# A hybrid decoder layer on one core: the first expert quad written out, two sums moved, and dense weights rotating over seven ring slots

### What does this kernel compute?

```python
mod = (silu(c) @ w_ada + b_ada)                      # six vectors: sh1, sc1, gt1, sh2, sc2, gt2
h = rmsnorm(x, norm1) * (1 + sc1) + sh1
da_q, da_k, da_v, ml_qk, ml_v, ml_o, ml_if, g_a, g_m = split(h @ w_in)
y_a = diff_attention(da_q, da_k, da_v)               # 4 heads
y_m = rmsnorm(sigmoid(ml_o) * mlstm(silu(conv(ml_qk)), ml_v, ml_if), mlstm_norm)
merged = sigmoid(g_a) * (y_a @ w_br_a) + sigmoid(g_m) * (y_m @ w_br_m)
x = x + gt1 * (merged @ w_out)
h2 = rmsnorm(x, norm2) * (1 + sc2) + sh2
# 4 groups of 8 experts, best group, best two experts in it
for gi in range(4):
    hid = silu(h2 @ w_e1[gi]) * (h2 @ w_e3[gi]) * gate[:, gi]
    y += hid @ w_e2[gi]
return rmsnorm(x + gt2 * y, norm_f)
```

### Which lines change?

It does five things. Dense and ada units rotate over seven ring slots (8, 9, 0 to 4) in place of ten. Ring slots 5, 6 and 7 go to expert units as soon as their blocks are spent, so that seven expert units are issued between dense ones (`EARLY`), from the seventh dense or ada unit on; before, there were six, from the fourteenth on. VectorE's last two sums of the second gate vector stand behind the low parts of the attention output (`y_low`) and no longer ahead of them. The last transposes of x stand behind the first of four parts of the router logits, before behind the third. And the first quad is written out on TensorE, ScalarE and VectorE: its sigmoid comes ahead of the gathers' evacuations for the second quad, its hidden values are transposed into the up bank, and its down products come ahead of the second half of that gather; its second up product (w3) now follows a transpose and the gate rows. The hunk that adds the semaphore `gates_t` to the list of names is left out here.

```diff
--- before.py
+++ after.py
@@ -122,17 +122,17 @@
     kind, k = UNITS[n]
     if kind == "mod":
         return MOD_HOME[k]
-    return k if kind == "block" else (RING - 2 + n - NFIRST) % RING
-
-
-LAST = [place(n) for n in range(NPRE - RING, NPRE)]
-RELEASES = [(SPARE, None), (X_HOME, "mod"), (ATT, "mixed"), (XN_HOME, "aT3"), (LAST[0], "sum15"),
-            (LAST[1], "sum16"), (LAST[2], "bra1"), (LAST[3], "bra3"), (LAST[4], "brm1"), (MQK, "brm3"), (LAST[5], "brm3")]
-RELEASES += [(QKT, "merged"), (LAST[6], "wo0"), (LAST[7], "wo1"), (hi_slot("wo1"), "wo1"), (LAST[8], "wo2"),
-             (hi_slot("wo2"), "wo2"), (LAST[9], "wo3"), (hi_slot("wo3"), "wo3"), (SLOTS - 1, "wo3"),
-             (HT, "lg"), (LATE, "x2n")]
+    return k if kind == "block" else TURNING[(n - NFIRST) % len(TURNING)]
+
+
+TURNING = (8, 9, 0, 1, 2, 3, 4)
+LAST = [place(n) for n in range(NPRE - len(TURNING), NPRE)]
+RELEASES = [(SPARE, None), (X_HOME, "mod"), (5, "k5"), (6, "k6"), (7, "v1"), (ATT, "mixed"), (XN_HOME, "aT3"),
+            (LAST[0], "bra3"), (LAST[1], "brm1"), (MQK, "brm3"), (LAST[2], "brm3"), (QKT, "merged"), (LAST[3], "wo0"),
+            (LAST[4], "wo1"), (hi_slot("wo1"), "wo1"), (LAST[5], "wo2"), (hi_slot("wo2"), "wo2"), (LAST[6], "wo3"),
+            (hi_slot("wo3"), "wo3"), (SLOTS - 1, "wo3"), (HT, "lg"), (LATE, "x2n")]
 ORDER = [i for i, _ in RELEASES]
-EARLY = {NFIRST + 13: (0, 1), NFIRST + 17: (2,), NFIRST + 25: (3,), NFIRST + 36: (4, 5)}
+EARLY = {NFIRST + 6: (0, 1), NFIRST + 8: (2, 3), NFIRST + 10: (4,), NFIRST + 17: (5,), NFIRST + 25: (6,)}
 assert len(set(ORDER)) == XSLOTS
 
 BANK, TURN, HELD = {}, {}, [0] * 8
@@ -448,6 +448,9 @@
 
                 job = RELEASES[m][1]
                 if job is None:
+                    return
+                if job[0] == "k":
+                    sp.wait_ge(s["k_done"], int(job[1:]) + 1)
                     return
                 if job == "mod":
                     sp.wait_ge(s["mod1"], MOD_HOME.index(X_HOME) + 1)
@@ -805,11 +808,12 @@
 
             gather_half(0, 0, 1)
             gather_half(0, 1, 2, pb("g1"))
-            with act.Fori(0, NQ // 2 - 1) as i:
-                for b in range(2):
-                    quad(i * 2 + b, b)
-            quad(NQ - 2, 0)
-            quad(NQ - 1, 1, True)
+            act.wait_ge(used, UP_UNITS)
+            act.activation(sig, up_bank[:, 0:F], ACT.Sigmoid).then_inc(s["sig_r"], 1)
+            gather_half(1, 0, 3)
+            gather_half(1, 1, 4)
+            for q in range(1, NQ):
+                quad(q, q % 2, q == NQ - 1)
             act.wait_ge(s["flag_r"], 1)
             over = act.value_load(flag[0:1, 0:1], min_val=0, max_val=1)
             with act.If(over > 0):
@@ -1106,9 +1110,6 @@
                 view = osig[:, tt, :].rearrange("p (h n) -> p h n", h=4)
                 dve.tensor_tensor(view, view, S("r3", 8)[:, 4 * tt:4 * tt + 4].unsqueeze(2).to_broadcast([P, 4, P]),
                                   ALU.mult).then_inc(s["hn_r"], 1)
-            sums_of(5, 2)
-            sums_of(5, 3)
-            columns(S("G2", KD), 5).then_inc(s["gate_c"], 1)
 
             def y_low(name, i):
 
@@ -1130,6 +1131,9 @@
 
             y_low("a", 0)
             y_low("a", 1)
+            sums_of(5, 2)
+            sums_of(5, 3)
+            columns(S("G2", KD), 5).then_inc(s["gate_c"], 1)
             gated_a(0)
             gated_a(1)
             y_low("m", 0)
@@ -1302,13 +1306,34 @@
                 if not final:
                     ins.then_inc(s["o_dve"], 1)
 
+            def swiglu(it, last=False):
+
+                dve.wait_ge(s["sig_r"], it + 1)
+                dve.tensor_tensor(act_a, up_bank[:, 0:F], sig, ALU.mult).then_inc(s["moe_chain"], 1)
+                dve.wait_ge(s["moe_chain"], it * MC + (2 if last else 3))
+                dve.tensor_tensor(hid, up_bank[:, F:2 * F], act_a, ALU.mult).then_inc(s["hid_done"], 1)
+
+            def gated_outs(it):
+
+                for c in range(2):
+                    dve.wait_ge(used, it * QU + UP_UNITS + 2 * c + 2)
+                    sl = slice(512 * c, 512 * c + 512)
+                    ins = dve.tensor_tensor(outs2[:, sl], out_banks[c][:], gt2b[:, sl], ALU.mult)
+                return ins
+
             dve.wait_ge(s["pt_full"], 1)
             dve.tensor_copy(ptg[:, 0].rearrange("p t n -> p (t n)"), token_bank[:, 0:T]).then_inc(s["pt_evac"], 1)
+            one_hot(slice(QUAD, 2 * QUAD), 0, 2)
             spread(gt2b, 2, (1,))
-            with dve.Fori(0, NQ // 2 - 1) as i:
-                for b in range(2):
-                    quad(i * 2 + b, i * 2 + b, b, i * 2 + b)
-            quad(NQ - 2, NQ - 2, 0, NQ - 2)
+            swiglu(0)
+            dve.wait_ge(s["pt_full"], 2)
+            dve.tensor_copy(hidT.rearrange("p f n -> p (f n)"), up_bank[:, 0:T]).then_inc(s["hT_evac"], 1)
+            gated_outs(0).then_inc(s["o_dve"], 1)
+            dve.wait_ge(s["gates_t"], 1)
+            dve.wait_ge(s["scat"], 1)
+            dve.tensor_copy(ptg[:, 1].rearrange("p t n -> p (t n)"), token_bank[:, 0:T]).then_inc(s["pt_evac"], 1)
+            for q in range(1, NQ - 1):
+                quad(q, q, q % 2, q)
             dve.wait_ge(s["flag_r"], 1)
             over = dve.value_load(flag[0:1, 0:1], min_val=0, max_val=1)
             with dve.If(over > 0):
@@ -1694,10 +1719,12 @@
                                         start=(k == 0 and tt == 0), stop=(k == KD - 1), skip_group_check=True)
                 return ins
 
-            for i in range(3):
+            pe.wait_ge(*free("x2T0"))
+            logits((0, 1))
+            turn_x(3)
+            for i in (1, 2):
                 pe.wait_ge(*free(f"x2T{i}"))
                 logits((2 * i, 2 * i + 1))
-            turn_x(3)
             pe.wait_ge(*free("x2T3"))
             filled(logits((6, 7)), "lg")
 
@@ -1738,14 +1765,24 @@
                                         pone[:, tt].rearrange("p a n -> p (a n)"), start=(tt == 0), stop=(tt == TT - 1))
                 ins.then_inc(s["g_full"], 1)
 
+            def turn_gates():
+
+                for tt in range(TT):
+                    ins = pe.transpose(token_bank[:, tt * P:(tt + 1) * P], pgate[:, tt].rearrange("p a n -> p (a n)"), ident)
+                return ins
+
+            def turn_hidden(target):
+
+                for f in range(2):
+                    ins = pe.transpose(target[:, f * P:(f + 1) * P], hid[:, f * P:(f + 1) * P], ident)
+                return ins
+
             def turn(with_hidden, with_gates=True):
 
-                for tt in range(TT if with_gates else 0):
-                    ins = pe.transpose(token_bank[:, tt * P:(tt + 1) * P], pgate[:, tt].rearrange("p a n -> p (a n)"), ident)
+                if with_gates:
+                    ins = turn_gates()
                 if with_hidden:
-                    for f in range(2):
-                        ins = pe.transpose(token_bank[:, T + f * P:T + (f + 1) * P],
-                                           hid[:, f * P:(f + 1) * P], ident)
+                    ins = turn_hidden(token_bank[:, T:2 * T])
                 ins.then_inc(s["pt_full"], 1)
 
             def arrived(w, e, r, j):
@@ -1785,29 +1822,43 @@
                             if f == 1 and e % 2 == 1:
                                 ins.then_inc(used, 1)
 
+            def first_quad():
+
+                pe.wait_ge(s["g_evac"], 1)
+                pe.wait_ge(s["hid_done"], 1)
+                up("w1", 0, 0, 0)
+                pe.wait_ge(s["pg_ready"], 1)
+                turn(False)
+                gate_rows(2, 1)
+                up("w3", 0, 0, 0)
+                pe.wait_ge(s["pt_evac"], 2)
+                pe.wait_ge(s["pg_ready"], 2)
+                gather(0)
+                pe.wait_ge(s["hid_done"], 2)
+                turn_hidden(up_bank[:, 0:T]).then_inc(s["pt_full"], 1)
+                pe.wait_ge(s["hT_evac"], 1)
+                pe.wait_ge(*free("gt2b1"))
+                down(0, 0)
+                pe.wait_ge(s["g_evac"], 3)
+                gather(1)
+                pe.wait_ge(s["g_evac"], 4)
+                turn_gates().then_inc(s["gates_t"], 1)
+
             def quad(r, j, last=False, final=False):
                 it, b = r * LOOP + j, j % 2
-                first = isinstance(r, int) and r + j == 0
-                pe.wait_ge(s["g_evac"], 1 if first else it * 2 + 2)
+                pe.wait_ge(s["g_evac"], it * 2 + 2)
                 pe.wait_ge(s["hid_done"], it + 1)
                 up("w1", r, j, b)
-                if first:
-                    up("w3", r, j, b)
-                    pe.wait_ge(s["pg_ready"], 1)
-                    turn(False)
-                    gate_rows(2, 1)
                 pe.wait_ge(s["pt_evac"], it + 2)
                 if not last:
                     pe.wait_ge(s["pg_ready"], it + 2)
                     gather(0)
-                if not first:
-                    pe.wait_ge(s["o_dve"], it + 1)
-                    scatter(1 - b, False).then_inc(s["scat"], 1)
```

(12 more changed lines are left out.)

### Where does the old version spend its time?

The page is one execution under the profiler, slowest core; times in us unless marked ns, Lnnn a source line. Parts: engine busy times, 40 slices in busy tenths (PEclk is TensorE's granted clock), DMA queues, the critical chain, the costliest instruction groups (busy, mean ns, idle before and its releaser), DMA issues.

```text
span 446.3 us, 8095 instructions
## 1 busy us (share of the span) xinstructions
PE 386.6 (87%) x3348; PEld 302.4 (68%) x3348; DVE 190.4 (43%) x403; ACT 177.9 (40%) x330; POOL 156.5 (35%) x125
## 2 busy tenths in 40 slices
PE   6899999999999978999999569898898694683883
PEld 6789999899999978999957526363554261451340
DVE  3998367889957783373242120303021103001014
ACT  3667757795477581343443212130313020030023
POOL 0798898789684584877000000000000000000000
PEclk9999999999999998999969869999999899698798
DMA  8999998758999993998885979999999999999962
GB/s 332 422 420 421 419 420 358 291 182 321 421 421 368 377 321 130 398 389 350 333 343 211 423 289 425 423 419 420 419 421 423 420 419 422 420 421 419 420 285 95
DMA packets 23224, 163.23 MB, mean 366 GB/s; under 512 B 2577, under 2 KB 2705, under 8 KB 4369
## 3 DMA queue, kind: packets, MB, share of 16 engines
q1 hardware_dynamic: 23184, 162.68, 89.7%
HBM read 161.62 MB, written 1.05 MB: 364 GB/s over the span
## 4 chain that ended last, share of the span: by engine, by line
PE 71%; DMA 15%; DVE 6%; SPq 3%; ACT 3%; issue 1%; DVEq 0%
PE bank L1417 25%; PE bank L1771 10%; DMA home<-in_e 6%; DMA mqk<-in_e 6%; PE cs_b L1782 5%; PE bank L1737 5%; PE bank L1461 5%; PE bank L1726 4%; SPq L445 3%; PE bank L1466 2%; DMA ring<-in_rest 2%; PE bank L1708 1%; PE cs_b L1417 1%; PE bank L1664 1%; DVE ring L926 1%
## 5 line engine op out<-in xcount | busy, mean ns | idle before, releaser
L519 POOL TENSOR_TENSOR ring_r<-ring,his_r 128x512 fp32r<-128x512 f32 x120 | 156.2, 1336 | 41.0 <-ACT his_r L542 40.9
L795 ACT ACTIVATE raw<-bank,sm 128x128 f32<-128x128 f32 x60 | 22.5, 455 | 125.4 <-PE bank L1737 125.4
L542 ACT ACTIVATE his_r<-ring 128x2048 fp32r<-128x2048 f32 (+1 forms) x32 | 57.6, 1801 | 15.0 <-DMA ring<-in_rest 8.3
L1287 DVE TENSOR_TENSOR tmp<-bank,tmp 128x256 f32<-128x256 f32 x8 | 3.4, 425 | 126.6 <-ACT tmp L804 126.6
L1771 PE MATMUL bank<-ring,raw 128*32 128x256 f32 x448 | 44.2, 404 | 7.3 <-DMA mqk<-in_e 7.3
L1417 PE MATMUL bank<-his_r 128*128 128x256 f32 x288 | 41.3, 286 | 0.0
L926 DVE CUSTOM_DVE_ANT_0 ring<-ring,cs_b 128x1024 f32<-128x1024 f32 x32 | 37.7, 1215 | 0.8 <-DMA ring<-in_rest 0.5
L1417 PEld LDWEIGHTS bank<-his_r 128*128 128x128 f32 x288 | 36.8, 191 | 1.5 <-issue 1.4
L1737 PEld LDWEIGHTS bank<-const,gm 128*128 128x128 f32 x240 | 29.9, 200 | 9.4 <-issue 7.3
L1771 PE MATMUL bank<-his,raw 128*32 128x256 f32 x208 | 25.7, 434 | 11.9 <-DMA late<-in_e 8.1
L1771 PEld LDWEIGHTS bank<-ring,raw 128*32 128x32 f32 x448 | 22.5, 116 | 19.9 <-issue 11.8
(11 more groups left out here) (344 smaller groups left out, 759.8 us busy)
## 6 DMA issues: line engine op xcount, KB each, us to landing
ring<-in_e SPq DMA_DIRECT2D x44, 1024.0 KB, 22.2
ring<-in_rest SPq DMA_DIRECT2D x40, 1024.0 KB, 10.4
his<-in_e SPq DMA_DIRECT2D x16, 1024.0 KB, 21.2
home<-in_e SPq DMA_DIRECT2D x10, 1024.0 KB, 21.3
ring<-in_block SPq DMA_DIRECT2D x8, 768.0 KB, 21.2
free_unit<-in_e SPq DMA_DIRECT2D x5, 1024.0 KB, 18.4
o_att<-in_e SPq DMA_DIRECT2D x5, 1024.0 KB, 19.9
mqk<-in_e SPq DMA_DIRECT2D x4, 1024.0 KB, 16.7
```

What stands on the lines that cost most here:

```text
L519: pool.tensor_tensor(ring_r[:, slot_of(n), sl], ring[:, slot_of(n), sl], hi(d)[:, sl].bitcast(F32), ALU.subtract).then_inc(s["w_lo"], 1)
L542: act.activation(hi(d)[:, 0:WIDTH[d]], ring[:, slot_of(n), 0:WIDTH[d]], ACT.Copy).then_inc(s["w_hi"], 1)
L795: ins = act.activation(xg[:, b, k, :], source[:, j * P:(j + 1) * P], ACT.Identity, bias=S("B2", KD)[:, k:k + 1], scale=S("A2", KD)[:, k:k ...
```

### How long did it take before?

| | before |
|---|---|
| median of 3 runs | 447.94 us |
| the profiled execution | 448.08 us, span 446.3 us |
| TensorE busy | 386.6 us (87%) |
| VectorE busy | 190.4 us (43%) |
| ScalarE busy | 177.9 us (40%) |
| GpSimd busy | 156.5 us (35%) |
| DMA | 163.23 MB, mean 366 GB/s |
| mean granted TensorE clock | 0.946 |

### Did it help?

Slower: a run takes 2.6% more time than it did.

| | before | after |
|---|---|---|
| median | 447.56 us (4 runs, 447.18 to 448.19) | 458.65 us (4 runs, 457.97 to 462.55) |
| ratio after / before | | 1.0264 (95% interval 1.0205 to 1.0323) |
| span of the profiled execution | 446.3 us | 456.7 us |
| first up product of the first quad starts | 237.91 us | 251.68 us |
| last expert unit has landed | 424.14 us | 434.57 us |

The kernel became slower by 11.1 us. Two differences of rows hold nearly all of it. The first quad starts 13.8 us later. From that start to the landing of the last unit it takes 182.9 us, before 186.2 us, so 3.3 us come back. That is the 10.4 us by which the span grew.

A forecast was written before the change was run, and what follows sets the result against it. The weight stream was taken to bound the kernel from about 268 us, its end following TensorE's arrival at the first quad. Sum: 447.9 - 2.6 - 0.6 + 8 = 452.7, stated as 451.8 us, range 441 to 457.

The forecast's parts named there:

- the direction: Whole kernel: slower by over 0.2%, chance 0.68; faster by over 0.2% had 0.25, within 0.2% had 0.07.
- the early expert units gain nothing by themselves: Before the first quad: 22 expert units fill every free slot anyway, so prefetching three units earlier gains nothing by itself.
- the written-out quad closes a hole of 2.6 us in the weight stream: First quad: with the sigmoid ahead of the second gather, down units are freed some 10 us sooner, saving 2.6 us.
- moving two sums behind the low parts is worth 4.4 us of TensorE's idle time: Dense stage, wait before 169.27 us: moving the two sums, taken alone, gives back 4.4 us of TensorE idle time.
- the transposes ahead of the logits hide 0.6 us: Router logits: moving the last transposes of x ahead of them hides one copy of 0.6 us.
- seven slots make TensorE 8 us late: Dense stage: the seven-slot ring delays loads, low parts end near 177 us, and TensorE reaches the first quad 8 us late.
- both places it named: Dense stage: a unit landing near 114 us stops TensorE about 3.6 us; another lands near 165 instead of 153.78 us.
- The case in which loads over seven slots still come in time: Dense stage, strongest opposite case: the 4.4 us come back too and the kernel ends at 440.5 us.

### Why the prediction had the direction right and the size wrong

**The main cause.** Rotating the dense units over seven ring slots instead of ten, with the three slots given to early expert loads, costs 19 to 20 us: put alone into the kernel before, it took 466.32 us against 446.94 us (19.4 us more), and taken out of the changed kernel, which then took 438.55 us, it gave 20.1 us back. All the other parts of the change together gained 8.4 us (446.94 to 438.55). The units came late because their loads waited for slots. From 125 to 130 us the DMA engines moved 5 GB/s in the changed kernel and 428 GB/s before, and from 99 us until the loads issued at 101.57 us, which lead to the first late landing, they stood still. No run moved the ring without the early expert loads. But in the changed kernel no expert load was issued among the four that end in the late landing at 114.95 us, nor from 129.49 us to the one at 142.13 us, nor from 145.7 us to the one at 173.35 us.

**That the early expert units gain nothing by themselves: right.** The prediction held that all 22 slots are full before the first quad in any case, so that the end follows the time at which TensorE gets there. With the written-out quad the last unit landed 182.9 us behind the first up product with ten slots and with seven. With the old quad it was 186.2 us with ten slots and 184.0 us with seven. The traces put most of that difference down to the clock and not to loading: the down products, which free the slots, began 23.3 and 21.2 us behind the first up product, and 16 matmuls ahead of them took 3.67 and 2.04 us.

**That the written-out quad closes a hole of 2.6 us in the weight stream: right in kind, and smaller than forecast.** The DMA share of the 20 us concerned rose from 0.87 to 1.01. From the first up product to the last landing it takes 3.3 us less than before, but with seven slots and the old quad it already took 2.2 us less, at a DMA share of 0.98. So with seven slots 1.1 us is left for the written-out quad (184.0 to 182.9). Put alone into the kernel before, it gave 1.7 us (446.94 to 445.25).

**That moving two sums behind the low parts is worth 4.4 us of TensorE's idle time: right, with ten slots.** TensorE went on at 164.8 instead of 169.4 us, and because it had hardly stopped, it also kept its clock, which made the next 48 matmuls 1.5 us shorter. With seven slots the low parts are held up by the late unit's split and by the high parts. There the wait was 6.4 us with the sums moved and 10.8 us without, so the move again saved 4.4 us, but out of a longer wait.

**That the transposes ahead of the logits hide 0.6 us: seen at its place, and lost again right behind it.** With ten slots, from the end of the last residual's product to the eight matmuls that load the residual into the output banks, it took 5.38 us with the move (214.12 to 219.50 us) and 6.12 us without (220.18 to 226.30 us). Those eight matmuls then took 6.38 and 5.78 us, at a granted clock of 0.56 and 0.61. So up to the gate rows behind the routing hardly anything was left: 12.55 against 12.69 us.

**That seven slots make TensorE 8 us late: the step that failed.** The prediction put the low parts of the attention output at 177 us; they let TensorE go on at 184.4 us. The mechanism was right at both places it named, except that TensorE stood at the first one for the second output gate and not for the copies for attention, which stand behind the same split. At that place, the second gate projection's unit waits for a sum and the next unit is the fourth transfer in line: it landed at 114.95 us (forecast 114), and TensorE stopped for 4.8 us (forecast 3.6). At the last one, a unit waits for the second merge gate: it landed at 173.35 us (forecast 165). What failed is the term of 8 us, the delay that the late units add up to: the low parts came 15.2 us later than before (184.4 for 169.3). Three things between the two places had been left out:

- After the first stop the granted clock fell. The next attention products took about twice as long, and the gate projection after them 7.11 us instead of 5.71. A stop of 4.8 us became a delay of 7.4 us (114.95 to 122.35 us at the start of that projection).
- A third late split stood in between. The unit for the second merge gate landed at 142.1 us, and the squares of the attention output stand behind its split on ScalarE. Their normalization frees the PSUM bank that the first merge gate's product takes, so TensorE stood again, and that product started at 148.73 us instead of 137.20. The prediction followed the transfers and two engines' queues there, but not that bank.
- The delays feed themselves. With seven slots a unit is issued when a later matmul is done, and each stop of TensorE makes that matmul later still. The issue of the transfer that set the last stop became free at 163.07 us instead of 142.94, so 20.1 us later, and it landed 19.6 us later (173.35 for 153.76), where the forecast had 11.2 us (165 for 153.78).

With the ring cost at 12.4 us gross (8 plus the 4.4 of the sums, which it had counted in), the forecast was 7 to 8 us short of the measured 19.4 to 20.1. The other terms came out within 1 us of their sum: 7.6 us were forecast for quad, logits and sums, and 8.4 us were measured. That is partly luck, as the quad gave 1.7 us for 2.6, and the sums and logits gave 6.7 us (445.25 to 438.55) for 5.0, some 1.5 us of it by the clock. The case in which loads over seven slots still come in time had been put at 440.5 us (its terms add up to 440.3). It did not come about with seven slots, and with ten the kernel took 438.55 us.

**What turns a late load into a stop.** With seven slots kept and only the order of ScalarE's work changed, so that six splits stand behind small work that is ready earlier, the kernel took 444.03 us, 14.6 us below the changed kernel. So most of the cost is not that weights come too late for their own products. It is that ScalarE works in program order, and a split that waits for its DMA holds up gates, squares and copies that TensorE needs sooner. The rest, 6.7 us at the first up product, stays with the seven slots: the low parts of two units are late for their matmuls by 3.9 us together, and sums on VectorE wait for their units.

The Trainium skill, page "Perfetto Trace Analysis", section "Optimization Strategy", says that the same gap repeating on the engine that should be saturated can mean too few buffers for the next tile. Here several gaps, not one that repeats, came in with three slots fewer and went when they were back (14.9 us of waits, 0.2 us with ten slots), so the trace agrees that slots were short. The run with ScalarE reordered adds that 14.6 of the 20.1 us came back with the three slots still missing.

### What carries over to other kernels?

Before a ring is made shorter, list for each transfer the event that frees its slot, and set it against the time at which the first work behind it in any engine's program is needed, not against the time at which its own matmul needs it. In an engine that works in order, what waits for a DMA belongs behind the small work that is already ready. Loading the next stage's data sooner gains nothing where its slots are full at the stage's start anyway: there the wins were in what frees the first slots (1.7 us by the timed runs) and in the time at which the stage is reached (6.2 us from two sums and the clock behind them).

### What did the runs show of the hardware that was not expected?

**A stop of TensorE is paid again in clock.** In the changed kernel, after the stop of 4.8 us, four matmuls of 256 columns took 2.07 us, and the first eight of the gate projection behind them 2.05 us, where eight take 1.12 us later in the same projection. After the stop of 6.4 us the granted clock was 0.50 in the stretch behind it, its lower level of 1.2 GHz of 2.4. With ten slots, where TensorE waited for only 0.2 us at this place, it was 1.00. The changed kernel first, then the one with ten slots:

```profile
180.00:190.00 10.00, 5.56 (x26) 5.56 (x27) 8.16 (x14) 5.56 (x6) 8.61 (x8) 0.50 0.32 118
```

```profile
160.00:170.00 10.00, 9.78 (x82) 9.57 (x81) 8.51 (x15) 6.05 (x7) 8.65 (x7) 1.00 0.52 188
```

The first up product came 13.8 us later for 10.5 us more of waiting in the dense stage, even though the stretch from there to the gate rows behind the routing was shorter by 2.5 us (10.4 for 12.9). Most of the other 5.8 us is slower work behind the stops. The Trainium skill, page "TensorE: Matmul & The Clock Gate", section "What's actually happening", describes two levels of the array's clock, the lower one the default, released by activity; both levels show in these rows.

**The clock also fell where TensorE had hardly stopped, and not in every kernel.** The eight matmuls of 512 columns that load the residual into the output banks took 6.57 us in the timeline with ten slots and, in the same code, 3.68 us with seven slots. First ten slots, then seven:

```profile
214.00:219.00 5.00, 4.59 (x40) 4.51 (x38) 2.04 (x10) 3.68 (x9) 0.00 (x0) 0.93 0.82 285
219.00:226.00 7.00, 7.00 (x15) 3.28 (x14) 3.76 (x26) 2.81 (x7) 0.00 (x0) 0.56 0.95 400
```

```profile
236.00:241.00 5.00, 4.60 (x43) 4.51 (x41) 2.04 (x10) 3.48 (x9) 0.00 (x0) 1.00 0.80 290
241.00:246.00 5.00, 3.98 (x13) 1.75 (x12) 3.76 (x26) 3.01 (x7) 0.00 (x0) 1.00 1.02 431
```

TensorE was busy for 4.6 of 5 us ahead of it in both. The clock was low here in the kernel before and in the runs with ten slots or with the seven slots alone, and full in the two kernels with seven slots and the whole rest of the change. This rests on one traced execution of each kernel. Why TensorE kept its clock in these two was not found, and no run was made for it. From the end of the last residual's product to the gate rows it gives the changed kernel 2.1 us that the same code does not give with ten slots (10.44 for 12.55).
